# Two layers of a hybrid diffusion backbone: latent heads on four partition slices, weight slots in turn

## The chip, the cores and the metric

One core of a Trainium2 chip runs the whole step in fp32. The time is the device time of one execution in microseconds, the median of the timed runs. TensorE (PE) multiplies, VectorE (DVE) and ScalarE (ACT) do elementwise work, GpSimd (POOL) some of it, and SyncE (SP) issues most of the DMAs.

## What is computed

Two layers (DEPTH 2) over 128 prompt tokens and 512 latent tokens of width 1024. The modulated norm of each token goes through three mixers, which are gated, merged and projected; a gated feed-forward with a width-3 convolution follows. The lines below are cut, and the attention and the merge are written short.

```python
h = rms_norm(x, p['norm_mix']) * (1.0 + scale_m) + shift_m
aq, ak, av, bq_d, bkv_d, cq, ck, cv, gates = jnp.split(h @ p['w_in'], IN_SPLITS, axis=-1)
...
bq = (rms_norm(bq_d, p['mla_q_norm']) @ p['w_mla_q_up']).reshape(b, t, MLA_HEADS, MLA_QK_DIM)
bq = rms_norm(bq, p['mla_qk_norm'][0])
bk, bv = mla_expand(ckv, kpe, p)   # k = rms_norm([k_nope | k_pe]); 64 + 32 wide, 8 heads
...
ob = softmax(bq . bk / sqrt(96)) @ bv      # latent branch B; rope on the last 32
merged = g0 * (oa @ w_branch_a) + g1 * (ob @ w_branch_b) + g2 * (oc @ w_branch_c)
x = x + gate_m * (merged @ p['w_o'])
h = rms_norm(x, p['norm_ffn']) * (1.0 + scale_f) + shift_f
x = x + gate_f * conv_ffn(h, p)
```

Branch A is differential attention (heads of 64), B is the latent branch (8 heads of 96: 64 without position, 32 with), C is grouped attention (8 query heads and 2 key heads of 64). Prompt tokens read prompt keys only; latent tokens read 128 cached keys and their own 512.

## The kernel before

A plan is written out in Python (`head`, `mixers` and what follows them), and each engine walks the same list of steps in the same order; an engine does its part of a step and waits on semaphores for the others. So whatever stands ahead in the list stands ahead in each engine's queue.

The large products run in three passes of a reduced-precision fp32 form. Each weight unit comes by DMA into one of two slots of `raw`; ACT copies it rounded (`whi`, L1828), DVE takes the remainder (`wlo`, L2209): that is the step `split`. The activations are rounded (`hhi`, by ACT, L1820) and have a remainder as well (`hlo`, by DVE, L2193). A norm is put on in a step `apply`: DVE multiplies each 128-channel tile by the reciprocal norm (L2174, `times_rstd`), ACT modulates it (L1810, two operations, one for prompt and one for latent tokens) and rounds it (L1820), DVE takes the remainder (`correct`). `hf` holds four tiles. At the start of layer 1 four products `tm` run right behind the norm; the step `cache` loads and prepares the cached keys of the layer. In layer 0 the weight slots are evened before the feed-forward and the output projection begin (`count["unit"] += count["unit"] % 2`), so each begins in slot 0.

Attention goes by a pair of heads and a block of 128 queries. `score` (PE, L1663) makes 5 x 128 key columns for two heads as two halves of 320 each; fp32 matmuls, each of which shows as two records. DVE takes the maximum (L2294), ACT the exponential of each head (L1961), PE transposes (L1677) and multiplies with the values (L1711). Between these PE gets fillers: pieces of the gates (L1501) or of the adaLN product (L1336). A block with q=0 (L1651) is that of the prompt queries, for both pairs of heads, 128 keys wide. In branches A and C a head has 64 rows, so its two heads lie in the partition slices 0 to 63 and 64 to 127. In B a head has 96 rows and all its matmuls use the same rows; the second head's scores wait for the second exponential of the block before, the first head's for the first alone.

Branch B is done in two halves of four heads (two pairs; nine score calls a half). Before a half starts, 11 items `up` are prepared: PE makes four heads of q or k for a tile of tokens, ACT copies them to `stage` (L1885) and squares them into `tmpq` (L1899), DVE and POOL make the norm and the rotation (the last sum is L2224, the POOL products L2532), PE transposes (L1602), ACT copies into `qB` or `kB` (L1915). The last item of a half lies between its first and second score call.

At the end of the mixers `modulation` makes shift and scale vectors for the second norm and for the next layer (L2097 an add, L2102 a scale, for each of two parts), and the next gate product (L1479) waits for all four.

Of the kernel before, what the change touches and what calls it, by code (L numbers as in the profile page):

```python
# [39 lines left out]
P = 128  # L40
# [31 lines left out]
SUM_W = 32  # L72
TAIL_AT = 256
# [23 lines left out]
def build_plan():  # L97
# [362 lines left out]
    def head(l, left):  # L460
# [9 lines left out]
        if l:  # L470
# [15 lines left out]
            add("apply", which=0, ks=range(2, 6), kept=False)  # L486

    def mixers(more):
# [102 lines left out]
        add("mod", part=1, of=at["l"])  # L591
        if more:
            add("mod", part=0, of=at["l"] + 1)
        branch(2)

    def fm_steps(kind, width, k):

        def unit(s, a, **first):
            out = [dict(step="unit", src=kind, slot=s, a=a, of=k["l"], **k)]
            for j in range(2):  # L600
                out.append(dict(step="split", l=k["l"], slot=s, sub=j, off=j * width, width=width, last=j == 1,
                                cols=(KD, P) if kind == "wo" else None))
                out.append(dict(step=kind, sub=j, s=s, a=a, first=bool(first), **first, **k))
            return out
# [36 lines left out]
    def fm_units(kind, n, width, before, between=(), lag=0, early=(), behind=(), **k):  # L641
# [3 lines left out]
        count["unit"] += count["unit"] % 2  # L645
# [20 lines left out]
    def ffn(l):  # L666
# [13 lines left out]
        own, next_split = left[:1], [dict(step="split", l=l, slot=1, sub=0, off=0, width=SUB, last=False, cols=None, early=True)]  # L680
# [28 lines left out]
def look_back(plan):  # L709
# [3 lines left out]
    applied = normed = 0  # L713
    used = {1: -2, 0: 0}
    for s in plan:
        k = s["step"]
        if k == "loop":
            look_back(s["body"])
            used = {1: splits - 2, 0: splits}
# [37 lines left out]
def signals(s):  # L757
# [37 lines left out]
    if k == "mod":  # L795
        return dict(mod_ready=2)
# [47 lines left out]
    if k == "score":  # L844
        if s["q"] == 0:
            return dict(cscore_done=1, cmax_ready=1, csub_ready=1)
        return dict(score0_done=1, score1_done=1, max_ready=2)
# [100 lines left out]
def turn_parts(it):  # L948
# [3 lines left out]
            "up": [(i * QK, QK) for i in range(4)]}[it["kind"]]  # L952
# [18 lines left out]
def program(nc, x_ctx, x_lat, c_lat, cache_dk, cache_dv, cache_ckv, cache_kpe, cache_gk, cache_gv, c_ctx,  # L971
# [5 lines left out]
    with ctx:  # L977
# [131 lines left out]

        def rope_views(it):  # L1110

            c, nh, dh = it["groups"][0]
# [168 lines left out]
        def _(pe):  # L1281
# [13 lines left out]
            if True:  # L1295
# [12 lines left out]
                def pair3_free():  # L1308

                    bank6_free()  # L1310
# [3 lines left out]
                def bank6_free():  # L1314
# [3 lines left out]
                    pe.wait_ge(S["mod_ready"], n("mod_ready"))  # L1318
# [164 lines left out]
                def gate_part(s):  # L1483
                    ks = s["ks"]
                    if ks[0] == 0:
                        sub_waits(s)
                        pair3_free()
# [137 lines left out]
                def score_views(br, p, m):  # L1625
# [4 lines left out]
                    if br == "B":  # L1630
                        h = (2 * p + m) % 4
                        return qB[0:QK, h, :], kB[0:QK, h, :]
                    return qC[rows, p, :], kC[rows, :]

                def score(s):
# [9 lines left out]
                    pe.wait_ge(S["exp_done"], n("exp_done", -int(br == "B" and q > 0)))  # L1645
                    pe.wait_ge(S["csub_ready"], n("csub_ready"))
                    if q == 0:
                        for i in range(2):
                            for m in range(2):
                                qt, kt = score_views(br, p + i, m)  # L1650
                                mm = pe.matmul(bank(2 * m)[:, i * P:(i + 1) * P], qt[:, 0:P], kt[:, 0:P],  # L1651
                                               start=True, stop=True)
# [3 lines left out]
                    if br == "B":  # L1656
# [963 lines left out]
```

## Time and profile before

| | us |
|---|---|
| median of three runs | 2523.8 (2519.32 to 2524.89) |
| profiled execution | 2520.69 |
| its span, granted clock | 2518.6, 0.998 |

The page gives for each engine its busy tenths in 40 slices of the span, and the costliest groups of instructions. Two lines of the first kind and two of the second:

```profile
PE   8999999999999999999999999999999999999999
DVE  4675376637664544254446743775476554433452
...
L2294 DVE TENSOR_REDUCE negmax<-ps 128x1 f32<-128x640 f32 x192 | 151.1, 820 | 62.3 <-PE ps L1663 61.2
L1961 ACT ACTIVATE prob<-ps,negmax 128x640 f32<-128x640 f32 x192 | 150.5, 792 | 68.2 <-DVE negmax L2294 68.2
```

A group's line reads: line, engine, operation, tile written and read, shape, count, then busy us and mean ns of one, then the engine's idle time just before them and what ended it. Times in a timeline are microseconds from the start of the span.

### The profile page before, as it was taken

Reading aid. Unit: us, or ns where it says so; the run is one execution under the profiler, and the core shown is the slowest. Engines: PE = TensorE matmul, PEld = TensorE weight load, DVE = VectorE, ACT = ScalarE, POOL = GpSimd, SP = SyncE. Lnnn points to the kernel's source line nnn. Section 1 sums busy time; section 2 is a strip of 40 time slices with the busy share of each in tenths; the row PEclk is TensorE's granted clock in tenths of the full one; section 3 lists DMA queues with packets and bytes.
Section 4 is the critical chain, followed back from the end, with each engine's and each line's share of the span. In section 5 each row is a group of like instructions: output and inputs, shape, how many; then the busy total and the mean of one; then the engine's idle time right before and its main releaser. Section 6 shows DMA issues by size and latency. Waiting matters only on the chain. (4 is left out here: it accounts for less than half of the span.)

```text
span 2518.6 us, 42591 instructions
## 1 busy us (share of the span) xinstructions
PE 2439.6 (97%) x16943; PEld 2222.4 (88%) x16943; DVE 1357.5 (54%) x2417; ACT 980.6 (39%) x1728; POOL 415.2 (16%) x350
## 2 busy tenths in 40 slices
PE   8999999999999999999999999999999999999999
PEld 6878976897798999999977799678878989999999
DVE  4675376637664544254446743775476554433452
ACT  5453355424434332133244534453344253322332
POOL 0500022022010221023004001121310103200220
PEclk9999999999999999999999999999999999999999
DMA  8212233322132222322322022322211412222222
GB/s 269 75 34 68 74 122 108 110 82 54 24 121 64 67 83 64 87 67 71 118 87 76 18 81 66 106 85 68 88 35 33 136 51 82 65 76 80 73 69 84
DMA packets 254365, 202.80 MB, mean 81 GB/s; under 512 B 10128, under 2 KB 237442, under 8 KB 254210
## 3 DMA queue, kind: packets, MB, share of 16 engines
q1 hardware_dynamic: 247106, 197.68, 26.0%
q10 hardware_dynamic: 7104, 2.95, 0.4%
q8 instruction: 110, 1.80, 0.3%
q14 instruction: 45, 0.37, 0.0%
HBM read 196.51 MB, written 4.10 MB: 80 GB/s over the span
## 5 line engine op out<-in xcount | busy, mean ns | idle before, releaser
L2209 DVE TENSOR_TENSOR wlo<-raw,whi 128x1024 fp32r<-128x1024 f32 (+4 forms) x284 | 354.5, 1248 | 427.7 <-ACT whi L1828 426.4
L1828 ACT ACTIVATE whi<-raw 128x1024 fp32r<-128x1024 f32 (+4 forms) x284 | 278.0, 979 | 392.0 <-PE ps L1479 317.2
L1479 PE MATMUL ps<-hhi,whi 128*128 128x320 f32 x1856 | 423.6, 309 | 4.4 <-DVE scale L2102 2.2
L1479 PE MATMUL ps<-hhi,wlo 128*128 128x320 f32 x1856 | 423.0, 309 | 0.0
L1479 PE MATMUL ps<-hlo,whi 128*128 128x320 f32 x1856 | 422.8, 309 | 0.0
L1479 PEld LDWEIGHTS ps<-hhi,whi 128*128 128x128 f32 x1856 | 310.2, 188 | 5.7 <-issue 2.3
L1479 PEld LDWEIGHTS ps<-hhi,wlo 128*128 128x128 f32 x1856 | 310.2, 188 | 0.0
L1479 PEld LDWEIGHTS ps<-hlo,whi 128*128 128x128 f32 x1856 | 310.2, 188 | 0.0
L2538 POOL TENSOR_TENSOR rstd<-smean,mhalf 128x4 f32<-128x4 f32 (+3 forms) x96 | 114.2, 1192 | 526.5 <-DVE smean L2270 525.7
L2565 POOL TENSOR_TENSOR va<-va,vg 128x640 f32<-128x640 f32 x40 | 96.7, 2418 | 597.3 <-DVE va L2471 597.3
L2294 DVE TENSOR_REDUCE negmax<-ps 128x1 f32<-128x640 f32 x192 | 151.1, 820 | 62.3 <-PE ps L1663 61.2
L1501 PE MATMUL ps<-hhi,whi 128*128 128x320 f32 x512 | 176.3, 344 | 1.5 <-issue 1.5
L1961 ACT ACTIVATE prob<-ps,negmax 128x640 f32<-128x640 f32 x192 | 150.5, 792 | 68.2 <-DVE negmax L2294 68.2
L1479 PE MATMUL ps<-ahi,whi 128*128 128x320 f32 x694 | 158.5, 309 | 0.7 <-DVE alo L2486 0.7
L1501 PE MATMUL ps<-hhi,wlo 128*128 128x320 f32 x512 | 158.2, 309 | 0.0
L1479 PE MATMUL ps<-alo,whi 128*128 128x320 f32 x694 | 158.1, 309 | 0.0
L1501 PE MATMUL ps<-hlo,whi 128*128 128x320 f32 x512 | 158.1, 309 | 0.0
L1479 PE MATMUL ps<-ahi,wlo 128*128 128x320 f32 x694 | 158.0, 309 | 0.0
L1971 ACT ACTIVATE probT<-ps 128x512 f32<-128x512 f32 (+1 forms) x172 | 88.2, 513 | 161.0 <-PE ps L1677 161.0
L1464 PE MATMUL ps<-whi,hhi 128*128 128x512 f32 (+2 forms) x400 | 146.4, 366 | 1.1 <-ACT vC L1865 0.9
L1466 PE MATMUL ps<-whi,hlo 128*128 128x512 f32 (+2 forms) x400 | 144.6, 361 | 0.0
L1465 PE MATMUL ps<-wlo,hhi 128*128 128x512 f32 (+2 forms) x400 | 144.1, 360 | 0.0
(263 smaller groups left out, 4260.9 us busy)
## 6 DMA issues: line engine op xcount, KB each, us to landing
raw<-in_w_up SPq DMA_DIRECT2D x88, 512.0 KB, 5.0
raw<-in_w_in SPq DMA_DIRECT2D x40, 1024.0 KB, 5.2
raw<-in_w_ada SPq DMA_DIRECT2D x29, 1024.0 KB, 5.3
raw<-in_w_down SPq DMA_DIRECT2D x16, 768.0 KB, 4.9
raw<-in_w_down SPq DMA_DIRECT2D x16, 640.0 KB, 4.5
adaw<-in_w_ada SPq DMA_DIRECT2D x8, 1024.0 KB, 12.1
raw<-in_w_o SPq DMA_DIRECT2D x8, 1024.0 KB, 6.6
raw<-in_w_branch_a SPq DMA_DIRECT2D x4, 1024.0 KB, 6.0
```

Of the source, the lines that this page charges most:

```text
L1464: pe.matmul(out, hhi[:, kt, c], wh, start=kt == 0, stop=False)
L1465: pe.matmul(out, hhi[:, kt, c], wl, start=False, stop=False)
L1466: mm = pe.matmul(out, hlo[:, kt, c], wh, start=False, stop=kt == KD - 1)
L1479: mm = pe.matmul(out, w[:, sub, c], m[:, kt, o:o + HALF], start=first and i == 0 and a == 0, stop=last and i == len(ks) - 1 and a == 2)
L1501: mm = pe.matmul(bank(6)[:, OFF:], w[:, s["sub"], c], m[:, kt, o:o + HALF], start=kt == a == 0, stop=kt == KD - 1 and a == 2)
L1828: act.activation(dst(whi), src, ACT.Copy).then_inc(S["hi_ready"], 1)
L1961: act.activation(prob[:, slot + m, :], run(m), ACT.Exp, bias=negmax[:, at], accum_out=sums)\
L1971: act.activation(probT[:, s["n"] % 2, 4 * j:4 * j + w, :], bank(4, w * P).rearrange("p (k c) -> p k c", c=P), ACT.Copy)\
L2209: dve.tensor_tensor(dst(wlo), src, dst(whi).bitcast(F32), ALU.subtract).then_inc(S["lo_ready"], 1)
L2294: dve.tensor_reduce(negmax[:, slot + m:slot + m + 1], run(m), AX.X, ALU.max, negate=True)\
L2538: pool.tensor_tensor(rstd[:, par, 0:heads], smean[:, par, 0:heads], mhalf[:, 0:heads], ALU.pow)\
L2565: pool.tensor_tensor(a, a, vg[:, s["s"], :], ALU.mult).then_inc(S["prod_ready"], 1)
```

## The change

- **Latent heads in blocks of 32 rows.** A pair of heads takes two tiles of `qB`/`kB`. The first holds four blocks (block 0 of head 0, block 0 of head 1, block 1 of head 0, block 1 of head 1), the second the two rotated blocks, stored twice. A score call is now three waves of four matmuls on the four slices: first each slice with one block of one head and one half of the keys; then the rotated blocks; then, behind a wait on a semaphore of PE's own (`lat_half`), the first tile again with the halves of the keys exchanged. All are K=32 and add up in the same banks. Both heads' scores are complete at the end, and the call begins when both exponentials of the block before are done. The call with q=0 has twelve smaller matmuls with the wait behind the sixth.
- **The items** are copied and squared in two operations, the last rope sum writes the rotated block twice, and the transposes are 128 wide instead of 96.
- **q=0 scores** of all branches go to four banks instead of two.
- **Start of layer 1:** tiles 4 to 7 of the norm are put on between the first products, the prefetch comes ahead of the second product, and `cache` comes behind the fourth.
- **Second norm:** the corrections of the first two tiles are put off behind later multiplications, and tiles 2 and 5 are rounded by DVE instead of ACT.
- **Modulation:** both adds come first, then both scales, and the gate product waits only for the adds.
- **Slots in turn:** the slots are no longer evened; a phase begins with the slot whose turn it is.

```diff
-            add("apply", which=0, ks=range(2, 6), kept=False)
+            add("apply", which=0, ks=range(2, 4), kept=False)
...
         if at["l"]:
+            for s in range(4):
+                if s == 1:
+                    prefetch(2)
+                if s in (1, 2):
+                    add("apply", which=0, ks=range(2 * s + 2, 2 * s + 4), kept=False)
+                gemm("tm", w=512, s=s, first=True, after_norm=True)
             add("cache", b=0)
-            for s in range(4):
-                if s == 2:
-                    add("apply", which=0, ks=range(6, KD), kept=False)
-                gemm("tm", w=512, s=s, first=True, after_norm=True)
...
-        add("mod", part=1, of=at["l"])
-        if more:
-            add("mod", part=0, of=at["l"] + 1)
+        add("mod", parts=[(1, at["l"])] + [(0, at["l"] + 1)] * more)
...
+        odd = count["unit"] % 2
+
         def unit(s, a, **first):
-            out = [dict(step="unit", src=kind, slot=s, a=a, of=k["l"], **k)]
+            out = [dict(step="unit", src=kind, slot=(s + odd) % 2, a=a, of=k["l"], **k)]
             for j in range(2):
...
-        count["unit"] += count["unit"] % 2
...
-        norm2 += [step("apply", which=1, ks=range(2), kept=False)] + tails("tail", [3])
-        norm2 += [step("apply", which=1, ks=range(2, KD), kept=False)] + tails("tail_turn", range(3))
+        norm2 += [step("apply", which=1, ks=range(2), kept=False, later=True)] + tails("tail", [3])
+        norm2 += [step("apply", which=1, ks=range(2, KD), kept=False, by_dve=ROUNDED_BY_DVE)] + tails("tail_turn", range(3))
...
+    if plan[0]["step"] == "unit" and plan[0]["slot"] == 0:
+        used = {0: -2, 1: 0}
...
+            last = [x["slot"] for x in s["body"] if x["step"] == "unit"][-1]
+            used = {1 - last: splits - 2, last: splits}
...
+        elif k == "mod":
+            scales = len(s["parts"])
+        elif k in ("gate_part", "gate"):
+            s["scales"], scales = scales, 0
...
-            "up": [(i * QK, QK) for i in range(4)]}[it["kind"]]
+            "up": [(i * P, P) for i in range(4)]}[it["kind"]]
...
+        def by_head(x, lo=0, hi=3):
+
+            pairs = x.rearrange("p (i b m d) -> p i m b d", i=2, b=4, m=2)
+            return pairs[:, :, :, lo:hi, :]
...
-                    pe.wait_ge(S["mod_ready"], n("mod_ready"))
+                    pe.wait_ge(S["mod_ready"], n("mod_ready", -scales))
...
+                def latent_scores(outs, dup):
+
+                    def part(i, m, g, rope, start=False, stop=False):
+                        p, out, q, k = outs[i][m]
+                        qt, kt = latent_views(p, g, rope)
+                        return pe.matmul(out, qt[:, q], kt[:, k], start=start, stop=stop)
+
+                    for i in range(2):
+                        for m in range(2):
+                            mm = part(i, m, 2 * i + m, 0, start=True)
+                    for i in range(1 + dup):
+                        for m in range(2):
+                            mm = part(i, m, 2 * i + m, 1)
+                    mm.then_inc(S["lat_half"], 1)
+                    pe.wait_ge(S["lat_half"], n("lat_half", 1))
+                    if not dup:
+                        for m in range(2):
+                            part(1, m, m, 1)
+                    made = [part(1, m, m, 0, stop=True) for m in range(2)]
+                    return made + [part(0, m, 2 + m, 0, stop=True) for m in range(2)]
...
-                    pe.wait_ge(S["exp_done"], n("exp_done", -int(br == "B" and q > 0)))
+                    pe.wait_ge(S["exp_done"], n("exp_done"))
                     pe.wait_ge(S["csub_ready"], n("csub_ready"))
+                    if q == 0 and br == "B":
+                        own = slice(0, P)
+                        made = latent_scores([[(p + i, bank(2 * m + i, P), own, own) for m in range(2)] for i in range(2)], False)
+                        made[3].then_inc(S["cscore_done"], 1)
+                        return
...
+                    if br == "B":
+                        of = slice(q * P, (q + 1) * P)
+                        made = latent_scores([[(p, halves(m)[j][0], of, slice(SEQ + j * HALF, SEQ + (j + 1) * HALF)) for m in range(2)]
+                                              for j in range(2)], True)
+                        made[2].then_inc(S["score0_done"], 1)
+                        made[3].then_inc(S["score1_done"], 1)
+                        return
...
-                    if br == "B":
-                        steps.sort()
...
-                        if br == "B" and m and not j:
-                            pe.wait_ge(S["exp_done"], n("exp_done"))
...
+                        if k in s.get("by_dve", ()):
+                            continue
                         act.wait_ge(S["hf_ready"], n("hf_ready", i + 1))
+                        if k - 1 in s.get("by_dve", ()):
+                            act.wait_ge(S["hhi_ready"], n("hhi_ready", i))
                         act.activation(hhi[:, k, :], h, ACT.Copy).then_inc(S["hhi_ready"], 1)
...
+                    if it["kind"] == "up":
+                        for i in range(2):
+                            ins = act.activation(tmpq[:, it["par"], i * 2 * QK:(i + 1) * 2 * QK].rearrange("p (m b d) -> p m b d", m=2, b=3),
+                                                 by_head(stage[:, it["slot"], :])[:, i], ACT.Square)
+                        ins.then_inc(S["sqr_done"], 1)
+                        return
...
-                               "up": lambda: (qB[0:QK, :, q] if it.get("q") else kB[0:QK, :, k])}[kind]()
-                        src = {"ck": turned[:, 0, :], "bc": turned[:, 0, :], "up": turned[0:QK, :, :]}.get(kind, turned)
...
+                    for part, of in parts:
+                        a, b = ends[part]
+                        c = ADA_AT + (0 if part or not of else 2 * (2 * ADA_TAIL[0] - ADA_FIRST))
+                        dve.tensor_tensor(mod[:, of, a:b, :], bank(6)[:, c:c + 2 * (b - a)].rearrange("p (t j) -> p t j", j=2),
+                                          PT[:, of, a:b].unsqueeze(2).to_broadcast([P, b - a, 2]), ALU.add).then_inc(S["mod_ready"], 1)
+                    dve.wait_ge(S["mod_ready"], n("mod_ready", len(parts)))
+                    for part, of in parts:
+                        g, t = ((P_NM, KD), (P_NF, 4 * KD))[part]
+                        m = min(KD, ends[part][1] - t)
+                        dve.scalar_tensor_tensor(out=scale[:, of, part, 0:m, :], in0=mod[:, of, t:t + m, :], scalar=1.0,
+                                                 in1=PT[:, of, g:g + m].unsqueeze(2).to_broadcast([P, m, 2]),
+                                                 op0=ALU.add, op1=ALU.mult).then_inc(S["mod_ready"], 1)
...
+                    def correct(k, modulated, rounded, by_dve):
+                        dve.wait_ge(S["hf_ready"], modulated)
+                        if by_dve:
+                            dve.wait_ge(S["hhi_ready"], rounded - 1)
+                            dve.tensor_copy(hhi[:, k, :], hf[:, k % 4, :]).then_inc(S["hhi_ready"], 1)
+                        dve.wait_ge(S["hhi_ready"], rounded)
                         dve.tensor_tensor(hlo[:, k, :], hf[:, k % 4, :], hhi[:, k, :].bitcast(F32), ALU.subtract)\
...
                     for i, k in enumerate(ks):
+                        if s["which"] and len(to_correct) > 3:
+                            correct(*to_correct.pop(0))
                         if not s["kept"]:
                             if k >= 4:
                                 dve.wait_ge(S["hlo_ready"], n("hlo_ready", i - 3))
                             times_rstd(k, rows67)
-                        if i >= 2:
-                            correct(i - 2)
-                    for i in range(max(0, len(ks) - 2), len(ks)):
-                        correct(i)
+                        to_correct.append((k, n("hf_ready", i + 1), n("hhi_ready", i + 1), k in s.get("by_dve", ())))
+                        if not s["which"] and len(to_correct) > 2:
+                            correct(*to_correct.pop(0))
+                    while to_correct and not s.get("later"):
+                        correct(*to_correct.pop(0))
...
+                        if it["kind"] == "up":
+                            x = stage[:, it["slot"], :].rearrange("p (i b c) -> p i b c", i=2, b=4)[:, :, 2:4, :]
+                            tc, ts = [x_[:, 0:4 * ROPE].rearrange("p (i c) -> p i c", i=2).unsqueeze(2).to_broadcast([P, 2, 2, 2 * ROPE])
+                                      for x_ in (tmpc, tmps)]
                         dve.tensor_tensor(x, tc, ts, ALU.add).then_inc(S["item_ready"], 1)
```

## Rows read from the trace of the kernel before

**Rows 1.** the page, busy time: busy us (share of the span) xinstructions, by engine

```profile
PE 2439.6 (97%) x16943; PEld 2222.4 (88%) x16943; DVE 1357.5 (54%) x2417; ACT 980.6 (39%) x1728; POOL 415.2 (16%) x350
```

**Rows 2.** PE's waits: engine, line, releaser: us in total, times, longest us

```profile
PE ps L1663 <- ACT prob L1961: 11.5, 16, 1.1
```

**Rows 3.** PE timeline, a latent score call: start us, us, what, xcount [idle before <-releaser]

```profile
355.39 2.42 PE L1663 MATMUL ps<-kB,qB 96*128 96x320 f32 x8
357.65 1.04 PE L1677 MATMUL ps<-ident,prob 128*128 128x128 f32 x8
```

**Rows 4.** PE timeline, latent steps with few fillers

```profile
1620.97 2.42 PE L1663 MATMUL ps<-kB,qB 96*128 96x320 f32 x8
...
1625.29 1.07 PE L1663 MATMUL ps<-kB,qB 96*128 96x320 f32 x3 [0.22 <-ACT prob L1961]
...
1712.49 2.42 PE L1663 MATMUL ps<-kB,qB 96*128 96x320 f32 x8
...
1717.40 1.88 PE L1663 MATMUL ps<-kB,qB 96*128 96x320 f32 x6
```

**Rows 5.** PE timeline, a grouped score call (branch C) and the next

```profile
666.36 1.35 PE L1663 MATMUL ps<-kC,qC 64*128 64x320 f32 x8
667.64 0.66 PE L1677 MATMUL ps<-ident,prob 128*128 128x128 f32 x4
...
670.53 1.08 PE L1663 MATMUL ps<-kC,qC 64*128 64x320 f32 x6 [1.00 <-ACT prob L1961]
```

**Rows 6.** timelines of PE and ACT, the start of a half of the latent heads

```profile
348.30 0.64 PE L1602 MATMUL ps<-ident,stage 128*96 128x128 f32 x4 [1.14 <-DVE stage L2224]
...
350.25 0.78 ACT L1961 ACTIVATE prob<-ps,negmax 128x640 f32<-128x640 f32 x1
...
350.44 1.04 PE L1663 MATMUL ps<-kB,qB 96*128 96x320 f32 x3 [0.50 <-issue]
```

**Rows 7.** squares and rope sums: count, duration ns min/median/max, first and last, forms

```profile
L1899 ACT ACTIVATE tmpq<-stage x96: 293/527/662, 63.7 to 1825.4; 128x384 f32<-128x384 f32 x54, 128x512 f32<-128x512 f32 x30, 128x128 f32<-128x128 f32 x12
...
L2224 DVE TENSOR_TENSOR stage<-tmpc,tmps x64: 291/293/695, 75.5 to 1837.0; 128x128 f32<-128x128 f32 x40, 128x512 f32<-128x512 f32 x24
```

**Rows 8.** PE timeline, the 128-column call of a half

```profile
367.07 1.16 PE L1651 MATMUL ps<-kB,qB 96*128 96x128 f32 x8
```

**Rows 9.** timelines of ACT, DVE and PE, first products of layer 1

```profile
1293.58 1.06 ACT L1828 ACTIVATE whi<-raw 128x1024 fp32r<-128x1024 f32 x1 [2.66 <-issue]
...
1294.67 1.22 DVE L2209 TENSOR_TENSOR wlo<-raw,whi 128x1024 fp32r<-128x1024 f32 x1 [2.82 <-ACT whi L1828]
...
1295.95 0.50 PE L1419 MATMUL ps<-whi,hhi 128*128 128x512 f32 x1 [3.39 <-DVE wlo L2209]
...
1297.01 1.20 ACT L1810 ACTIVATE hf<-hf,mod,scale 128x128 f32<-128x128 f32 x2 [2.37 <-DVE hf L2174]
...
1304.52 0.39 PE L1419 MATMUL ps<-whi,hhi 128*128 128x512 f32 x1
```

**Rows 10.** windows: stretch, us, PE, PEld, DVE, ACT, POOL busy (x), PEclk, DMA, GB/s

```profile
1297.00:1300.40 3.40, 3.40 (x10) 2.63 (x9) 1.19 (x2) 3.33 (x6) 0.00 (x0) 0.50 0.01 2
433.40:436.80 3.40, 3.40 (x22) 1.53 (x20) 2.75 (x6) 2.19 (x5) 0.00 (x0) 0.50 0.14 46
```

**Rows 11.** timelines of DVE, ACT and PE, the second norm of layer 0

```profile
797.04 1.55 DVE L2174 TENSOR_TENSOR hf<-xT,ps 128x640 f32<-128x640 f32 x2
...
803.85 1.20 ACT L1810 ACTIVATE hf<-hf,mod,scale 128x128 f32<-128x128 f32 x2 [1.48 <-DVE hf L2174]
...
805.88 1.29 PE L1550 MATMUL ps<-hhi,ahi 128*128 128x320 f32 x7 [1.70 <-ACT hhi L1820]
```

**Rows 12.** PE timeline, output projection of layer 0

```profile
731.24 0.56 PE L1479 MATMUL ps<-hhi,whi 128*128 128x320 f32 x2 [1.48 <-DVE wlo L2209]
...
735.15 0.57 PE L1479 MATMUL ps<-hhi,whi 128*128 128x320 f32 x2
```

**Rows 13.** PE timeline, the gate of branch C behind the modulation

```profile
694.32 0.54 PE L1479 MATMUL ps<-hhi,whi 128*128 128x320 f32 x2 [1.33 <-DVE scale L2102]
```

More of the change, by code:

```diff
@@ L72 @@
 SUM_W = 32
+ROUNDED_BY_DVE = (2, 5)
 TAIL_AT = 256
@@ L590, in mixers @@
         assert count["ada"] == (len(ADA_ORDER) if not more else ADA_TAIL[0] - len(ADA_NEXT))
-        add("mod", part=1, of=at["l"])
-        if more:
-            add("mod", part=0, of=at["l"] + 1)
+        add("mod", parts=[(1, at["l"])] + [(0, at["l"] + 1)] * more)
         branch(2)
     def fm_steps(kind, width, k):
+        odd = count["unit"] % 2
         def unit(s, a, **first):
-            out = [dict(step="unit", src=kind, slot=s, a=a, of=k["l"], **k)]
+            out = [dict(step="unit", src=kind, slot=(s + odd) % 2, a=a, of=k["l"], **k)]
             for j in range(2):
-                out.append(dict(step="split", l=k["l"], slot=s, sub=j, off=j * width, width=width, last=j == 1,
+                out.append(dict(step="split", l=k["l"], slot=(s + odd) % 2, sub=j, off=j * width, width=width, last=j == 1,
                                 cols=(KD, P) if kind == "wo" else None))
@@ L678, in stats @@
             return [step("stat", i=i, src=(None, 0, 1)[i], bank=6, last=i == 2) for i in js]
-        own, next_split = left[:1], [dict(step="split", l=l, slot=1, sub=0, off=0, width=SUB, last=False, cols=None, early=True)]
+        own, next_split = left[:1], [dict(step="split", l=l, slot=(1 + count["unit"]) % 2, sub=0, off=0, width=SUB, last=False, cols=None, early=True)]
         norm2 = stats([0]) + tails("tail", [0]) + stats([1, 2]) + [step("norm", which=1, bank=6, of=3)]
         norm2 += tails("tail", [1, 2]) + [step("diag")] + next_split + [step("spread", which=1, unread=2)]
-        norm2 += [step("apply", which=1, ks=range(2), kept=False)] + tails("tail", [3])
-        norm2 += [step("apply", which=1, ks=range(2, KD), kept=False)] + tails("tail_turn", range(3))
+        norm2 += [step("apply", which=1, ks=range(2), kept=False, later=True)] + tails("tail", [3])
+        norm2 += [step("apply", which=1, ks=range(2, KD), kept=False, by_dve=ROUNDED_BY_DVE)] + tails("tail_turn", range(3))
         for f0, nf in FPARTS:
@@ L795, in signals @@
     if k == "mod":
-        return dict(mod_ready=2)
+        return dict(mod_ready=2 * len(s["parts"]))
     if k == "norm":
@@ L1108, in sub_views @@
             return raw[:, slot, s["off"]:s["off"] + w], lambda x: sub_of(x, sub)[:, 0:w]
+        def by_head(x, lo=0, hi=3):
+            pairs = x.rearrange("p (i b m d) -> p i m b d", i=2, b=4, m=2)
+            return pairs[:, :, :, lo:hi, :]
         def rope_views(it):
+            if it["kind"] == "up":
+                half = ROPE // 2
+                tc, ts = [x_[:, 0:4 * ROPE].rearrange("p (i m d) -> p i m d", i=2, m=2) for x_ in (tmpc, tmps)]
+                x = stage[:, it["slot"], :].rearrange("p (i b m d) -> p i b m d", i=2, b=4, m=2)[:, :, 2, :, :]
+                cs = [roper[:, latent_tile(it), j, :].unsqueeze(1).unsqueeze(1).to_broadcast([P, 2, 2, ROPE]) for j in range(2)]
+                return NOPE, half, x, cs, tc, ts
             c, nh, dh = it["groups"][0]
@@ L1629, in score_views, with latent_views @@
                         return qA[rows, p, :], kA[rows, p, :]
-                    if br == "B":
-                        h = (2 * p + m) % 4
-                        return qB[0:QK, h, :], kB[0:QK, h, :]
                     return qC[rows, p, :], kC[rows, :]
+                def latent_views(p, g, rope):
+                    rows = slice(g * ROPE, (g + 1) * ROPE)
+                    return qB[rows, 2 * (p % 2) + rope, :], kB[rows, 2 * (p % 2) + rope, :]
+                def latent_scores(outs, dup):
[16 more added lines that the diff above has]
+                    return made + [part(0, m, 2 + m, 0, stop=True) for m in range(2)]
                 def score(s):
@@ L1898, in tick @@
                     act.wait_ge(S["ms_done"], n("ms_done", -s["sums_before"]))
+                    if it["kind"] == "up":
+                        for i in range(2):
+                            ins = act.activation(tmpq[:, it["par"], i * 2 * QK:(i + 1) * 2 * QK].rearrange("p (m b d) -> p m b d", m=2, b=3),
+                                                 by_head(stage[:, it["slot"], :])[:, i], ACT.Square)
+                        ins.then_inc(S["sqr_done"], 1)
+                        return
                     act.activation(tmpq[:, it["par"], a:b], stage[:, it["slot"], a:b], ACT.Square).then_inc(S["sqr_done"], 1)
@@ L2092, in modulation @@
                 def modulation(s):
-                    a, b = ((0, 2 * ADA_NEXT[0]), (ADA_FIRST, 2 * ADA_TAIL[0]))[s["part"]]
-                    of = s["of"]
+                    parts = s["parts"]
+                    ends = ((0, 2 * ADA_NEXT[0]), (ADA_FIRST, 2 * ADA_TAIL[0]))
                     dve.wait_ge(S["ada_done"], n("ada_done"))
-                    c = ADA_AT + (0 if s["part"] or not of else 2 * (2 * ADA_TAIL[0] - ADA_FIRST))
-                    dve.tensor_tensor(mod[:, of, a:b, :], bank(6)[:, c:c + 2 * (b - a)].rearrange("p (t j) -> p t j", j=2),
-                                      PT[:, of, a:b].unsqueeze(2).to_broadcast([P, b - a, 2]), ALU.add).then_inc(S["mod_ready"], 1)
@@ L2099, in modulation @@
-                    dve.wait_ge(S["mod_ready"], n("mod_ready", 1))
-                    g, t = ((P_NM, KD), (P_NF, 4 * KD))[s["part"]]
-                    m = min(KD, b - t)
-                    dve.scalar_tensor_tensor(out=scale[:, of, s["part"], 0:m, :], in0=mod[:, of, t:t + m, :], scalar=1.0,
-                                             in1=PT[:, of, g:g + m].unsqueeze(2).to_broadcast([P, m, 2]),
-                                             op0=ALU.add, op1=ALU.mult).then_inc(S["mod_ready"], 1)
@@ L2107, in tail_mod @@
+                    dve.wait_ge(S["mod_ready"], n("mod_ready", 2 * len(parts)))
                 def tail_mod(s):
```

52 lines of the change are left out of this document (27 added, 25 removed).

## Prediction

> **What bounds the kernel now.** I read the page's busy shares first. TensorE (PE) is busy 97% of the span, VectorE (DVE) 54%, ScalarE (ACT) 39% [rows 1]: a change is worth what it takes from PE's own work or from PE's idle time, and DVE and ACT count only where PE waits. Then PE's waits: a latent or a grouped score call (L1663) waits for an exponential (L1961) 16 times, 11.5 us in all, never more than 1.1 [rows 2]. Then the PE timeline at the places that the diff touches. 36 of PE's calls are latent score calls: two layers, two halves of four heads, nine blocks each (eight of 320 columns and one of 128).
>
> **Part 1: the latent scores.** Before, a call starts at 355.39 and the next work at 357.65: 2.26 for eight records, which run one after the other (two records make one fp32 matmul) [rows 3]. The merged row lasts 2.42, so a record ends 0.16 after its successor starts. A grouped call (C), whose heads lie in two slices of 64 rows, also has eight records of 320 columns, but is left after 1.28 (666.36 to 667.64) [rows 5]: slices run beside each other. With four rounds in 1.28 and eight in 2.26, a round costs 0.27 from start to start, the first 0.10 more, and leaving a sliced call 0.09 more.
>
> After, a call has three waves of four matmuls on four slices of 32 rows, so two rounds for each wave. No row shows four slices at once. Bounds: they share nothing more than two slices do (round 0.27), or no more runs at once than with two (twelve rounds). I take the first, since C's pair loses nothing against a single slice. Rounds then start at 0, 0.37, 0.64 and 0.91; the last ends at 0.91 + 0.43 = 1.34. Here the added wait (PE on its own matmuls) stands, and the third wave queues behind it. Its release I take at 0.08; the nearest row is PE's start 0.06 after the end of a DVE operation (1294.67 + 1.22 to 1295.95) [rows 9]. The third wave: 1.42, 1.79, left at 2.15. So a call gains 0.1, not half: the wait and twelve matmuls instead of four eat it.
>
> The Trainium skill ("TensorE: Matmul & The Clock Gate", section "Measured speedup vs the span model") gives 3.07x, not 4x, for four row slices of K=32 with N=512. By it a round would be 0.27 x 4 / 3.07 = 0.35, an estimate; what that makes of the time is the third rival. C's pair shows its full twofold, and no run here shows four.
>
> The call changes its wait too. Before, the first head's scores waited only for the first exponential of the block before, and the second head's for the second; now nothing of a call starts before both are done. With few fillers a latent step took 4.32 (1620.97 to 1625.29, 0.22 of it waiting) [rows 4]. C always waits for both: 4.17 with the call left at 1.28 and 1.00 of waiting [rows 5], so 2.89 from leaving to the next call. The latent step can then be no shorter than 2.15 + 2.89 = 5.04.
>
> In the timeline there are 32 steps from one latent call to the next: 4 at the starts of halves, 4 after the 128-column call, and 24 others. Of the 24, 12 are shorter than 5.04, from the first at 4.95 (350.44 to 355.39 [rows 6, 3]) to the last at 4.91 (1712.49 to 1717.40 [rows 4]), five of them 4.32 or 4.34. Lifting them adds 4.65 in all. The 12 longer ones have fillers enough and gain 0.1 each, -1.2. The last calls of the halves gain -0.4. The 128-column call is left after 1.16 - 0.16 = 1.00 now [rows 8]; its new form (six small matmuls, the wait, six more) I put at 1.40, an estimate by the same steps with shorter rounds: +0.4 x 4 = +1.6. Sum of this part: **+4.7**.
>
> **Part 2: the latent items (stage, square, rope) and the starts of halves.** For each of 44 items ACT copies and squares in two operations of half the width. An ACT operation of 128 columns takes 0.29, of 384 0.53 [rows 7], so 192 take 0.35 and two take 0.2 more than one of 384. DVE's rope sum writes 256 instead of 128 columns: 0.29 for 128 and 0.70 for 512 [rows 7] give 0.42, +0.13. Everywhere but at the starts of halves this lies beside PE's work, since both engines have half their time free [rows 1]; without that cover it would be some 0.3 x 44 = 13. At a start PE already waits for the last item's sum (1.14 at 348.30) [rows 6]: there I count 0.2 of ACT and three sums in line, +0.6. Right behind it the second call began as soon as the first exponential was done; the second runs from 350.25 for 0.78 [rows 6] and must now end: +0.78. That is +1.4 at three starts and 1.1 at the fourth, where part of the stretch runs at half clock (433.40) [rows 10]: **+5.2** (bounds 0 and 8).
>
> **Part 3: the start of layer 1.** ACT sat idle for 2.66 before the third weight split (1293.58), because the step that loads the cache stood ahead of it in ACT's order and waited for every correction; DVE's half of the split came at 1294.67 and PE sat idle for 3.39 until 1295.95 [rows 9]. Right after that idle time the granted clock was 0.50 for 3.40 us [rows 10], the lower level (1.2 GHz), which costs up to 1.7. After the change the cache comes behind the four products, the prefetch ahead of the second, and the third split is in time. Late next is the fourth split, which stands behind the last two tiles' modulation (1297.01 [rows 9]), now moved ahead of it: I let the fourth product start at 1302.0 instead of 1304.52 [rows 9], so **-2.5**. Bounds: -1.2 and all of 3.4 + 2.2 = -5.6. The cache's DMAs start later on their queue; their keys are read only in the mixers that follow.
>
> **Part 4: the second norm.** DVE multiplied tile 1 by 798.6 (797.04 + 1.55) [rows 11], but stood waiting to correct tiles 0 and 1 before it multiplied tile 2, so ACT idled for 1.48 until 803.85 and PE for 1.70 until 805.88 [rows 11]. With the corrections put off, ACT can modulate tile 2 from 802.37 (803.85 - 1.48) for 1.20. DVE corrects tile 1 from 802.2, when its rounding is done, for 0.8, multiplies tile 5 (0.77, half of 1.55) and rounds tile 2 (0.8, as I take it), so PE starts at 804.6: -1.3, twice, **-2.6** (bounds 0 and -3.4). Tile 3 then comes from ACT by 805.5, before PE's end of tile 2 (about 806.6), so nothing is late next.
>
> **Part 5: weight slots in turn.** In layer 0 the last branch unit and the first output-projection unit share slot 0, so the load waits for the other; PE idles 1.48 for the split at 731.24 [rows 12]. In turn the load is early. Next late is DVE's merge, for which PE waited until 735.15 [rows 12]; I let that come 1.15 earlier: **-1.15** (bounds 0 and -1.5). Layer 1 has the pattern already. **Part 6:** the gate waits for sums alone, no longer for the two scale operations between: of 1.33 idle at 694.32 [rows 13] 0.45 goes, and 0.2 in layer 1: **-0.65**. The four banks of the 128-column calls cost nothing: the same reduction over another view.
>
> **Sum.** +4.7 + 5.2 - 2.5 - 2.6 - 1.15 - 0.65 = +3.0. The profiled execution took 2520.69 with a span of 2518.6; that gives 2523.7. The median of the three timed runs is 2523.8, 3.1 above the profiled one, so the forecast is **2527** (2523.8 + 3.0).
>
> **Rivals.**
> *Faster.* The idle times of parts 3 to 6 go whole (5.6 + 3.4 + 1.5 + 1.3 = 11.8), and the 5.2 at the half starts is covered by fillers that PE has there. -11.8 + 4.7 = -7.1: 2517. For it: these waits end on one engine each. Against it: at each place a next late step is in sight. 0.22.
> *Clock.* The longer idle times at the four half starts (1.14 before, some 1.7 after, and then the second exponential) bring the half clock, as the 3.39 did. Four stretches at 1.7 each: +6.8, so 2534. It decides from the point where an idle time like that at 433.40 suffices, which already had such a stretch [rows 10]. 0.16.
> *Four slices are not fourfold.* At 0.35 for a round a call takes 0.48 more; on 32 calls +15.4: 2542. For it: nothing here shows four; against it: C's clean pair. 0.11.
> *The change doesn't do what it says:* waves run as pairs, twelve rounds. +1.6 x 36 = +58: 2584. 0.03.
>
> **How the numbers follow.** The forecast has 0.48; of its own spread (2519 to 2533) I give 0.40 to no change, 0.06 to slower and 0.02 to faster. No change means within 0.2%, 5 us, about what a measurement of this kernel can tell. Faster: 0.22 + 0.02 = 0.24; slower: 0.16 + 0.11 + 0.03 + 0.06 = 0.36. The range 2514 to 2540 leaves out the pairs, most of the third rival and the far tail of the first, under 0.2.
>
> **What would show it.** Latent calls left after 2.15 and no latent step without fillers under 5.0; over 2.5 for a call speaks for the third rival. Waits of L1663 for L1961 near 20 us instead of 11.5. At the half starts an idle time of 1.7 before L1602 and of 0.8 more before the second call. At the start of layer 1 no idle time at the third product and 2.5 to 2.8 at the fourth. At the second norm no more than 0.5. At the output projection of layer 0 0.3 at its fourth tile. More stretches at 0.50 than now would make the prediction wrong on the slow side; steps under 4.8 would on the fast side.

## The result

The changed kernel takes 2529.6 us, the median of nine runs (2527.29 to 2531.56). The kernel before, timed beside it nine times, takes 2520.71 (2518.87 to 2524.89). The ratio is 1.0032, with a 95% interval of 1.0022 to 1.0041: slower by 8.9 us, clear of 0.2%. The forecast of 2527 lay 2.6 below, and that it came so close is in part luck. Of the *difference* it had only a third, 3.0 instead of 8.9; but it was added to 2523.8, the median of the three runs shown beforehand, which is 3.1 above what nine runs give. It held no change within 0.2% for the likeliest outcome (0.40) and slower, which came, for the second (0.36).

The page of after, busy time (us, share, instructions), and its span:

```profile
span 2526.4 us, 43825 instructions
PE 2439.4 (97%) x17519; PEld 2210.1 (87%) x17519; DVE 1356.9 (54%) x2421; ACT 982.8 (39%) x1812; POOL 414.5 (16%) x350
```

PE is as busy as before (2439.4 against 2439.6 [rows 1]), and the span is 7.8 longer: the loss is idle time of PE, not work. Who makes it wait (us in total, times, longest):

```profile
PE ps L1713 <- ACT prob L2026: 11.1, 14, 1.1
PE ps L1621 <- DVE stage L2303: 9.7, 9, 1.6
PE ps L1661 <- issue: 6.2, 5, 1.3
...
PE ps L1661 <- ACT prob L2026: 4.6, 9, 1.0
PE ps L1438 <- DVE wlo L2284: 4.3, 2, 2.5
```

L1661 is the latent score call now, L1713 the score call of the other branches. Together they wait 15.7 for exponentials (before 11.5 [rows 2]), and L1661 another 6.2 that the view calls issue; experiment three shows that these too are waits for an exponential. The prediction looked for near 20 in all; it is 21.9.

**The latent call.** PE timelines of after: a call with fillers ahead of it, three calls with few fillers, the 128-column call.

```profile
363.71 2.27 PE L1661 MATMUL ps<-kB,qB 32*128 32x320 f32 x24
365.90 1.10 PE L1727 MATMUL ps<-ident,prob 128*128 128x128 f32 x8
...
1715.72 2.27 PE L1661 MATMUL ps<-kB,qB 32*128 32x320 f32 x24 [0.99 <-ACT prob L2026]
...
1720.82 2.27 PE L1661 MATMUL ps<-kB,qB 32*128 32x320 f32 x24 [0.84 <-ACT prob L2026]
...
1725.91 2.27 PE L1661 MATMUL ps<-kB,qB 32*128 32x320 f32 x24 [0.19 <-ACT prob L2026]
...
369.54 1.50 PE L1661 MATMUL ps<-kB,qB 32*128 32x128 f32 x24
370.97 0.44 PE L1727 MATMUL ps<-ident,prob 128*128 128x128 f32 x2
```

24 records, three times as many as before, are left (the next work of PE starts) after 2.19 (363.71 to 365.90), where eight were left after 2.26 [rows 3]. The step from call to call is 5.09 (1720.82 to 1725.91), where the steps in rows 4 are 4.32. The 128-column call is left after 1.43, where it was 1.00 [rows 8].

**The start of a half.** The last item, and the second call behind it:

```profile
349.81 0.66 PE L1621 MATMUL ps<-ident,stage 128*128 128x128 f32 x4 [1.61 <-DVE stage L2303]
...
352.75 2.26 PE L1661 MATMUL ps<-kB,qB 32*128 32x320 f32 x24 [1.28 <-issue]
```

1.61 and 1.28 stand where 1.14 and 0.50 stood [rows 6].

**The other places,** in the order gate, output projection (two rows), second norm of each layer, fourth product of layer 1:

```profile
699.41 0.54 PE L1498 MATMUL ps<-hhi,whi 128*128 128x320 f32 x2 [0.75 <-DVE scale L2170]
...
734.68 0.46 PE L1498 MATMUL ps<-hhi,whi 128*128 128x320 f32 x2
...
738.95 0.56 PE L1498 MATMUL ps<-hhi,whi 128*128 128x320 f32 x2 [0.58 <-DVE hlo L2484]
...
808.88 1.19 PE L1569 MATMUL ps<-hhi,ahi 128*128 128x320 f32 x7
...
2055.21 1.04 PE L1569 MATMUL ps<-hhi,ahi 128*128 128x320 f32 x6
...
1304.69 0.50 PE L1438 MATMUL ps<-whi,hhi 128*128 128x512 f32 x1 [2.48 <-DVE wlo L2284]
```

Each wait that was to go has gone or shrunk [rows 9, 11 to 13]. New ones stand at the fourth product (2.48) and in the output projection (0.58).

**The ledger.** PE runs the same matmuls in the same order in both kernels except in the latent calls, so the same matmul can be found in both traces, and the change of its distance is what a place costs:

| place | forecast | measured |
|---|---|---|
| start-up, up to the first latent call (343.87 to 344.91) | 0 | +1.0 |
| latent attention, layer 0 | } +9.9 | +4.6 |
| latent attention, layer 1 | } | +8.3 |
| modulation (694.32 to 699.41) | -0.65 | -0.6 |
| output projection, layer 0 | -1.15 | -1.3 |
| second norms | -2.6 | -1.0, -1.4 |
| start of layer 1 (1304.52 to 1304.69 at the fourth product) | -2.5 | -2.6 |
| rest, in small steps | 0 | +0.8 |
| span | +3.0 | +7.8 |

### The profile page after: what moved, and what is told of

Read it like the earlier page. It is cut to its first block and busy times, and to the rows that moved or that the text cites. A ratio compares the mean times of both kernels' runs of the same rounds, so it can differ in the third digit from the quotient of the medians.

```text
span 2526.4 us, 43825 instructions
## 1 busy us (share of the span) xinstructions
PE 2439.4 (97%) x17519; PEld 2210.1 (87%) x17519; DVE 1356.9 (54%) x2421; ACT 982.8 (39%) x1812; POOL 414.5 (16%) x350
```

## Experiments

**One. All edits but the latent ones.** The kernel is the one before with the hunks for `head`/`mixers`, `fm_steps`, `norm2`, `look_back`, `modulation`, ACT's and DVE's `apply` and the gate's wait, for instance:

```diff
+                if s in (1, 2):
+                    add("apply", which=0, ks=range(2 * s + 2, 2 * s + 4), kept=False)
+                gemm("tm", w=512, s=s, first=True, after_norm=True)
             add("cache", b=0)
...
-        count["unit"] += count["unit"] % 2
```

> The kernel before with the start of layer 1, the second norm, the modulation and the slots in turn changed, and the latent heads left as they were. Read place by place from the two traces, these edits took 0.6 (modulation), 1.1 (output projection of layer 0), 1.2 and 1.45 (second norms) and 2.6 (start of layer 1), 6.9 together. Theory (the whole loss lies in the latent part): 2520.7 - 6.9, about 2514. Rival (the gains were only slack left behind by the later arrival of the latent part): 2518 to 2521.

2515.33 (2513.09 to 2516.87), ratio 0.9974, interval 0.9963 to 0.9985. Timed again beside a later kernel:

> The kernel before with all edits but the latent ones, timed again beside the version with the fourth split moved. Both theories: 2514 to 2516, as before.

2515.75 (2514.11 to 2517.41), ratio 0.9977, interval 0.9968 to 0.9987. So these edits are worth 4.9 to 5.6, where the places gave 6.9 together: the theory holds, and why the amount is 1.3 to 2 smaller is not shown. They are a gain by themselves.

**Two. The latent edits alone.** The other hunks: `turn_parts`, `by_head`, `rope_views`, `latent_scores`, the exponential wait, the items, the four banks.

```diff
-                    pe.wait_ge(S["exp_done"], n("exp_done", -int(br == "B" and q > 0)))
+                    pe.wait_ge(S["exp_done"], n("exp_done"))
...
-            "up": [(i * QK, QK) for i in range(4)]}[it["kind"]]
+            "up": [(i * P, P) for i in range(4)]}[it["kind"]]
```

> The kernel before with the latent heads, items and the four banks changed and nothing else. Theory: four halves grow by 2.2, 1.8, 3.6 and 3.9, the items of the second halves by 0.7 and 0.8: +13, about 2534. Rival (part of what the trace after shows there comes from the other edits, or is start-up scatter): 2528 or less.

2534.33 (2533.41 to 2535.34), ratio 1.0047, interval 1.0030 to 1.0063: 13.4 above the kernel before beside it, as the theory had it. -5.6 and +13.4 make +7.8 together, the change as a whole +8.9.

**Three. The wait alone.** The kernel before, with this only:

```diff
-                    pe.wait_ge(S["exp_done"], n("exp_done", -int(br == "B" and q > 0)))
+                    pe.wait_ge(S["exp_done"], n("exp_done"))
...
-                        if br == "B" and m and not j:
-                            pe.wait_ge(S["exp_done"], n("exp_done"))
```

> The kernel before with one thing changed: every latent score call waits for both exponentials of the block before; heads, items and matmuls as before. Theory (it is the wait, not the form of the matmuls): no step without fillers under 2.26 + 2.89 = 5.15, thirteen steps lifted by 6.0 together, 0.78 at each of the four starts of halves, 3.1: +9, about 2530. Rival (the form costs: twelve matmuls, their own wait, the change of slices): 0 to +2, 2521 to 2523.

2530.89 (2527.63 to 2532.28), ratio 1.0037, interval 1.0024 to 1.0049: +10.0 by the medians, where +9 was expected. Its PE timeline, the same three steps as above and the start of a half:

```profile
1714.35 2.42 PE L1661 MATMUL ps<-kB,qB 96*128 96x320 f32 x8 [0.99 <-ACT prob L1959]
...
1719.45 2.42 PE L1661 MATMUL ps<-kB,qB 96*128 96x320 f32 x8 [0.84 <-ACT prob L1959]
...
1724.55 2.42 PE L1661 MATMUL ps<-kB,qB 96*128 96x320 f32 x8 [0.19 <-ACT prob L1959]
...
351.89 2.39 PE L1661 MATMUL ps<-kB,qB 96*128 96x320 f32 x8 [1.27 <-issue]
```

The heads are as before, and yet the steps are 5.10 and the waits 0.99, 0.84, 0.19 and 1.27, within 0.01 those of after (there 0.99, 0.84, 0.19, 1.28). The second call of the half waits 0.77 longer than the 0.50 of rows 6: that is the second exponential, though the view calls it issue. So most of the loss is the wait, and the rival, that the form of the matmuls costs nearly all, falls.

How much is left for the form, the traces tell. Between this kernel's trace and that of before, the four halves grow by 7.7 (1.0, 1.1, 2.7, 3.0, from the first to the last latent call of each); in after they grow by 11.5, and the items of the second halves add 1.4. Of these 12.9 the wait has 7.7. The other 5.2 are in the main the 128-column call (2.0), the items of the second halves (1.4) and the items at the half starts (1.6). The 7.7 is less than the 10.0 of the medians; this profiled execution took 2527.63, the least of its six, and the wait alone is not known closer than 7.7 to 10.

**Four. A shorter call.** After without the third wave and the wait ahead of it (a part of the latent scores is left out):

```diff
+                    if dup:
+                        return [part(i, m, 2 * i + m, 1, stop=True) for i in (1, 0) for m in range(2)]
```

> The kernel after without the third wave of the latent calls with 320 columns and without the wait ahead of it, so a part of each latent score is left out. Theory (a step is the length of the call plus 2.89, and a step with fillers is PE's own work, so both pass on the whole length of a call): calls left after 1.3 instead of 2.2, steps without fillers 4.2 instead of 5.09, 0.9 x 32 = 29 less, about 2500. Rival (a chain through the exponentials or the values sets the short steps whatever the call's length): the short steps stay above 4.8 and the time above 2510.

2505.71 (two runs, 2504.42 and 2507.0), 24 below after, where 29 was expected. Its PE timeline:

```profile
1694.11 1.36 PE L1661 MATMUL ps<-kB,qB 32*128 32x320 f32 x16 [0.99 <-ACT prob L2028]
...
1698.30 1.36 PE L1661 MATMUL ps<-kB,qB 32*128 32x320 f32 x16 [0.84 <-ACT prob L2028]
...
1703.20 1.36 PE L1661 MATMUL ps<-kB,qB 32*128 32x320 f32 x16 [0.91 <-ACT prob L2028]
...
361.86 1.36 PE L1661 MATMUL ps<-kB,qB 32*128 32x320 f32 x16
363.15 0.33 PE L1729 MATMUL ps<-ident,prob 128*128 128x128 f32 x1
```

The call is left after 1.29 and the short step takes 4.19 (1694.11 to 1698.30), with the same waits 0.99 and 0.84. A short step is the length of the call plus 2.8 to 2.9 at three lengths: 1.29 and 4.19, 2.19 and 5.09, 2.26 and 5.10. That is the law of the prediction. The steps with fillers fell by 0.9 as well (5.84 to 4.92).

It has a bound, which the last call of a half shows. Here DVE's timeline:

```profile
1699.50 1.23 DVE L2286 TENSOR_TENSOR wlo<-raw,whi 128x1024 fp32r<-128x1024 f32 x1 [0.16 <-ACT whi L1884]
1700.64 1.55 DVE L2377 TENSOR_REDUCE negmax<-ps 128x1 f32<-128x640 f32 x2
```

The step to that call is 4.90 (1698.30 to 1703.20; in the second half of layer 0 the same), only 0.19 less than in after. DVE takes the remainder of a weight split (1699.50) and only then begins the maximum 2.34 after the call began (1700.64), and PE waits 0.91 for the exponential. So at those two places the rival has its part: the shorter the call, the sooner another engine's work sets the step.

The expectation erred in its count. The first call of each of the four halves is followed by the wait for the item, which takes back what the call saves, and two steps gain 0.19 only: 26 calls times 0.9 is 23.4, and 0.4 more.

**Five. Two operations for one on ACT.** The kernel before, with ACT's copies and squares of the latent items in halves:

```diff
-                        act.activation(heads[:, :, 0:NOPE], kv[:, :, 0:NOPE], ACT.Copy)
+                        for i in range(2):
+                            act.activation(heads[:, 2 * i:2 * i + 2, 0:NOPE], kv[:, 2 * i:2 * i + 2, 0:NOPE], ACT.Copy)
...
+                            ins = act.activation(tmpq[:, it["par"], i * 2 * QK:(i + 1) * 2 * QK], stage[:, it["slot"], i * 2 * QK:(i + 1) * 2 * QK], ACT.Square)
```

> The kernel before with ACT's copies and squares of the latent items in two operations of half the width each, and nothing else. In the trace after, PE waits 0.47 for an item of the second half of heads where it did not before, and 0.46 more at each start of a half. Theory (ACT's extra operations are 0.1 to 0.2 of each, DVE's wider sum and the 128 wide transposes the rest): up to 0.4 in each second half and 0.2 to 0.3 at each start of a half, +1 to +2 over the span. Rival (it is DVE's wider sum): nothing measurable, under +0.5.

2522.4 (one run; the kernel before beside it took 2518.65 to 2525.81, so the time alone decides nothing, and the traces must). First this kernel at an item of the second half, then after at the same item, then this kernel at the start of a half:

```profile
405.80 0.61 PE L1602 MATMUL ps<-ident,stage 128*96 128x128 f32 x4 [0.47 <-DVE stage L2245]
```

```profile
408.06 0.63 PE L1621 MATMUL ps<-ident,stage 128*128 128x128 f32 x4 [0.47 <-DVE stage L2318]
```

```profile
349.23 0.64 PE L1602 MATMUL ps<-ident,stage 128*96 128x128 f32 x4 [1.23 <-DVE stage L2232]
```

Before, PE did not wait at that item at all. The 0.47 is wholly ACT's second operations: here it stands without any other part of the change. From the last call of a first half to the next half this kernel takes 0.66 and 0.81 more than before, in the two layers, as after does (0.67 and 0.76). How so little comes to 0.47, ACT's squares show, two items of before and then the same two of after:

```profile
399.29 0.53 ACT L1899 ACTIVATE tmpq<-stage 128x384 f32<-128x384 f32 x1
...
400.59 0.53 ACT L1899 ACTIVATE tmpq<-stage 128x384 f32<-128x384 f32 x1
```

```profile
402.54 0.61 ACT L1960 ACTIVATE tmpq<-stage 128x192 f32<-128x192 f32 x2
...
403.99 0.62 ACT L1960 ACTIVATE tmpq<-stage 128x192 f32<-128x192 f32 x2
```

The items follow each other on ACT at 1.45 instead of 1.30, and by the fourth that is 0.45. At the start of the half it gives 0.1 of the 0.47 between 1.14 and 1.61; the rest must come from what this kernel lacks, DVE's wider sum among it (0.43 instead of 0.29), which was not tried alone.

**Six. The fourth split.** In after ACT is idle for 1.75 just before the last two tiles, and the split comes behind them:

```profile
1298.59 1.20 ACT L1860 ACTIVATE hf<-hf,mod,scale 128x128 f32<-128x128 f32 x2 [1.75 <-DVE hf L2242]
...
1302.33 1.99 ACT L1882 ACTIVATE whi<-raw 128x1024 fp32r<-128x1024 f32 x2
```

The kernel of experiment one, with the prefetch ahead of the third product too:

```diff
-                if s == 1:
+                if s in (1, 2):
                     prefetch(2)
```

> The kernel before with all edits but the latent ones, and with the fourth weight split of the start of layer 1 put ahead of the modulation of the last two tiles (the prefetch stands ahead of the third product too). In the trace after, ACT is idle for 1.75 just there and PE waits 2.48 for that split later. Theory (the split is what is late, and ACT and DVE have the room): the wait goes, 1.3 to 2.5 less than the same kernel without the move, about 2513. Rival (DVE's half of the split pushes the multiplication of tile 6 back, so the last tiles are late instead): no difference from the kernel without the move.

2513.26 (2512.02 to 2515.67), ratio to the kernel before 0.9969, interval 0.9957 to 0.9981; the same kernel without the move took 2515.75 beside it. The fourth product of the kernel without the move, and then of that with it:

```profile
1298.61 0.50 PE L1427 MATMUL ps<-whi,hhi 128*128 128x512 f32 x1 [1.34 <-DVE wlo L2231]
```

```profile
1298.55 0.39 PE L1427 MATMUL ps<-whi,hhi 128*128 128x512 f32 x1
```

The wait is gone. That is worth 1.3 to 1.5 by the traces. The medians differ by 2.5 with ranges that overlap, so the size is not settled. In both traces here half the clock was granted just ahead of the place (at 1276.2 and at 1277.9), so PE came late to it; in after, where it was not, the wait was 2.48. This version is faster than both kernels, 7.4 below before and, measured at another time, 16 below after.

**Seven. The kernel before once more.**

> The kernel before unchanged, for a second profile. Theory (the stretches at half clock and the first 25 us scatter from run to run): the same latent steps to 0.01, but the stretches at 0.50 in part at other places and the first product up to 1 us earlier or later. Rival (both belong to the kernel): stretches at 23.8, 433.4 and 1297.0 again.

2519.74. Its windows (stretch, us, busy time of PE, PEld, DVE, ACT, POOL, clock, DMA) against those of rows 10, and its third product of layer 1:

```profile
21.00:27.80 6.80, 4.84 (x15) 3.34 (x18) 4.33 (x7) 5.67 (x9) 0.00 (x0) 0.50 1.10 348
434.00:437.40 3.40, 3.40 (x22) 1.50 (x20) 2.75 (x7) 2.25 (x5) 0.00 (x0) 0.51 0.17 49
1277.10:1283.90 6.80, 5.13 (x12) 4.09 (x13) 3.94 (x8) 4.23 (x8) 0.00 (x0) 0.50 0.47 157
2041.70:2045.10 3.40, 2.95 (x12) 2.85 (x12) 2.30 (x4) 1.89 (x5) 0.00 (x0) 0.50 0.00 0
```

```profile
1296.39 0.50 PE L1419 MATMUL ps<-whi,hhi 128*128 128x512 f32 x1 [1.30 <-DVE wlo L2209]
```

The same program had the lower clock at 433 again, but not at 1297, and had it at 1277 and 2041 instead. The stretch at 1277 cost PE 2.2, and the wait at the third product, 1.30 instead of 3.39 [rows 9], gave 2.1 back. The latent steps are the same. So the places of half clock near the norms scatter, and a single profile tells a place's worth only to 1 or 2 us.

## Why the prediction was right or wrong

- *The waves.* Right. A call has three waves on four slices, with the rounds at 0.27 as before; left after 2.19 against 2.15. No sign of the third rival (0.48 more) or of pairs. The next wave starts 0.09 after the end of the record that it waits for, where 0.08 was put.
- *The call and its fillers.* Wrong by 1.0 in the steps. A call was to save 0.1 where fillers fill the step, 1.2 in twelve, and 0.4 at the ends of halves. It is left 0.06 earlier, but the first transpose behind it lasts 0.33 instead of 0.27 and the steps stay 5.84. The term "left" was taken for work saved. The twelve are 0.2 shorter together, and one alone, 0.4 shorter, makes that up: the step from 435.71 ran in part at half clock before [rows 10].
- *No step under 5.04.* Right in kind: 5.09, and experiments three and four show the law, with DVE's bound on it. Twelve steps cost 5.3 instead of 4.65.
- *The 128-column call.* 1.43 against 1.40, but the next call comes 0.5 later each time, so 2.0 instead of 1.6.
- *The half starts.* Expected 5.2, measured 4.4: the 0.78 for the second exponential was exact (0.50 to 1.28), the chain ahead of it 0.47 instead of 0.6. ACT's two squares cost 0.09 more than the one, and its two copies 0.05, where 0.2 was put.
- *The items.* The step that failed: "everywhere but at the starts of halves this lies beside PE's work". ACT's second operation shows at one item of each second half (0.47 at 408.06), and the second halves begin 0.7 and 0.8 later, 1.4 in all. Half the time free on average is no cover where an engine has four items in a row and PE needs the fourth. The term was put at nothing there.
- *Start of layer 1.* Right, and what would be late next was right too: no wait at the third product, 2.48 at the fourth, -2.6 against -2.5.
- *Second norm.* The sum came out near (-1.0 and -1.4 against -2.6), in part by luck. The wait of 1.70 went whole, not to 0.4, yet no more was gained, since half the clock was granted just there:

```profile
804.90:808.30 3.40, 3.36 (x13) 3.36 (x14) 3.06 (x5) 3.37 (x7) 0.00 (x0) 0.50 0.00 0
2050.70:2054.10 3.40, 3.24 (x13) 2.83 (x12) 3.01 (x4) 3.37 (x8) 0.00 (x0) 0.50 0.02 5
```

  (windows of after). In layer 0 this slowed PE by 1.1 ahead of tile 2. The other error is DVE's rounding of tile 2, put at 0.8:

```profile
807.59 0.48 DVE L2263 CAST hhi<-hf 128x640 fp32r<-128x640 f32 x1
```

  It was done at 808.07, and PE came at 808.88. At the full clock PE would have come at about 808.0, an estimate (804.2 in before, and after is 3.8 later), and waited less than 0.2 where 0.4 was put. So the half clock took about 0.8 of the gain in layer 0, the faster rounding added 0.3, and two errors cancel in part.
- *Output projection, gate.* Right within 0.2; late next was DVE's merge, as said (0.58 at 738.95).
- *The clock rival.* It did not decide. After has none of its low stretches in the latent halves, although the idle times there grew. Of the other nine traces, the six with the old wait have six such stretches in all and the three with the new wait have three, so the longer idle times do not bring them more often. The latent edits alone show it once, at the start of a half in layer 0, where a call is left after 3.97 (timeline, then window, of the kernel of experiment two):

```profile
441.54 4.04 PE L1653 MATMUL ps<-kB,qB 32*128 32x320 f32 x24 [0.42 <-issue]
445.51 0.77 PE L1719 MATMUL ps<-ident,prob 128*128 128x128 f32 x3
```

```profile
439.20:446.00 6.80, 6.30 (x44) 2.89 (x44) 3.27 (x8) 2.15 (x5) 0.00 (x0) 0.50 0.50 156
```

- *The rest.* Start-up took 1.0 more in after. Half the clock was granted there from 16.40 as well, which the trace of before has only from 23.8:

```profile
16.40:19.80 3.40, 3.40 (x32) 1.35 (x32) 2.39 (x3) 0.00 (x0) 0.00 (x0) 0.50 1.07 358
```

  The kernel of experiment one has such a stretch in one of its two profiles (from 15.8) and not in the other, and their spans differ by 2.4 (2515.2 and 2512.8). So this is scatter, and what is compared is known no better than to some 1 to 2 us.

Summed: short steps +0.7, steps with fillers +1.0, 128-column calls +0.4, items with the ends of halves +1.8 (1.4 where -0.4 was put), half starts -0.8 make, to 0.1, the 3.0 by which the latent part exceeds its forecast of 9.9. The side edits came out as forecast in sum (-6.9). Start-up and small steps make 1.8, and the sum of the whole is 4.8 short.

## What to carry to other kernels

A matmul form that makes two results ready together takes away the overlap between them: here each of two heads could start when its own exponential was done, and the new form has to wait for the later one; that was +7.7 in the trace and +10 in the medians with the old matmuls in place, far more than the slices saved (a call is left 0.06 earlier). Whether slices in an order that completes one head earlier would gain, no run tried. Before making a call shorter, ask what its two ends wait for: where the chain is the call plus 2.8 to 2.9, only a call that is shorter *from the last thing it waits for* counts. And edits of one change are worth separating: the side edits alone gain 5, which the whole hides.

## What was not expected of the hardware

Four slices of 32 rows run fully beside each other: four records of the latent call start within 0.02, the next four 0.37 later and then 0.27, as single records did in the kernel before; 24 records take 2.19. The Trainium skill gives 3.07x for four row slices with N=512 ("TensorE: Matmul & The Clock Gate", "Measured speedup vs the span model"). With the 320 columns of fp32 here that does not show; by it the call would have taken 2.6, an estimate, and no run here has 512 columns. And a stretch at the lower clock (1.2 GHz) is nearly free where the engine has a wait right behind it: 2.2 lost and 2.1 given back in experiment seven.
